# Sums of squares on 32 rows a chunk, and weight-unit loops written out

**Profiler page.** How to read it: one execution, slowest core, us unless ns; L and a number is a source line. 1 busy time by engine, 2 the same in 40 slices (tenths; PEclk the granted TensorE clock), 3 DMA queues, 4 the chain that set the end, 5 groups by cost and what they waited for, 6 DMA issues and landing times.

```text
span 2335.9 us, 33115 instructions
## 1 busy us (share of the span) xinstructions
PE 2240.5 (96%) x12932; PEld 1951.8 (84%) x12932; DVE 1466.3 (63%) x1810; ACT 1014.4 (43%) x1429; POOL 82.2 (4%) x53
## 2 busy tenths in 40 slices
PE   7999999898999999999999999999999999999997
PEld 5787777676787788888899999999999889888886
DVE  6757888989965555654576676225358667732545
ACT  5546665653342555532536544223233465322331
POOL 0000010123000000000200000000000000000000
PEclk9999999999999999999999999999999999999998
DMA  4232223222222122233221122222223112223221
GB/s 155 82 110 82 92 99 103 95 72 72 90 90 90 55 101 96 91 124 144 80 106 37 55 91 90 91 90 90 91 73 107 59 38 84 97 90 106 92 90 54
DMA packets 35666, 207.74 MB, mean 89 GB/s; under 512 B 4930, under 2 KB 6978, under 8 KB 12132
## 3 DMA queue, kind: packets, MB, share of 16 engines
q1 hardware_dynamic: 29280, 194.66, 23.6%
q10 hardware_dynamic: 6276, 11.57, 1.7%
HBM read 204.05 MB, written 2.17 MB: 88 GB/s over the span
## 4 chain that ended last, share of the span: by engine, by line
PE 79%; DVE 12%; DVEq 4%; ACT 3%; issue 1%; ACTq 1%; DMA 0%
PE PS L515 25%; PE PS L517 24%; PE PS L519 24%; DVE vout L1861 4%; DVEq L1854 2%; PE PS L905 1%; DVE wlo L1632 1%; PE PS L931 1%; DVE hres L1730 1%; PE PS L615 1%; DVEq L1729 1%; PE PS L921 1%; ACT whi L1036 1%; DVE rstd L1662 1%; DVE zres L1728 0%
## 5 line engine op out<-in xcount | busy, mean ns | idle before, releaser
L515 PE MATMUL PS<-ahi,whi 128*128 128x512 f32 (+2 forms) x2376 | 736.2, 345 | 14.3 <-DVE xbc L1787 3.5
L517 PE MATMUL PS<-alo,whi 128*128 128x512 f32 (+2 forms) x2376 | 723.0, 339 | 0.0
L519 PE MATMUL PS<-ahi,wlo 128*128 128x512 f32 (+2 forms) x2376 | 721.9, 339 | 0.0
L1632 DVE TENSOR_TENSOR wlo<-raw,whi 128x2048 fp32r<-128x2048 f32 x174 | 398.4, 2290 | 466.4 <-ACT whi L1036 465.4
L1036 ACT ACTIVATE whi<-raw 128x2048 fp32r<-128x2048 f32 x168 | 321.7, 1915 | 644.5 <-PE PS L519 640.3
L515 PEld LDWEIGHTS PS<-ahi,whi 128*128 128x128 f32 x2376 | 416.0, 189 | 77.9 <-issue 28.8
L517 PEld LDWEIGHTS PS<-alo,whi 128*128 128x128 f32 x2376 | 415.4, 189 | 48.2 <-issue 1.7
L519 PEld LDWEIGHTS PS<-ahi,wlo 128*128 128x128 f32 x2376 | 415.0, 189 | 48.6
L515 PE MATMUL PS<-f2hi,whi 128*128 128x264 f32 (+2 forms) x800 | 215.2, 315 | 0.0
L517 PE MATMUL PS<-f2lo,whi 128*128 128x264 f32 (+2 forms) x800 | 215.1, 314 | 0.0
L519 PE MATMUL PS<-f2hi,wlo 128*128 128x264 f32 (+2 forms) x800 | 215.0, 314 | 0.0
(11 more groups left out here) (276 smaller groups left out, 2799.1 us busy)
## 6 DMA issues: line engine op xcount, KB each, us to landing
raw<-weights SPq DMA_DIRECT2D x181, 1024.0 KB, 4.8
acs_b<-acs_rows ACTq DMA_DIRECT2D x34, 256.0 KB, 3.3
const<-const ACTq DMA_DIRECT2D x2, 1232.0 KB, 5.6
x_in<-x_t SPq DMA_DIRECT2D x4, 512.0 KB, 5.1
out_t<-hres SPq DMA_DIRECT2D x16, 128.0 KB, 1.7
cols<-columns SPq DMA_DIRECT2D x1, 385.0 KB, 6.9
const<-const SPq DMA_DIRECT2D x1, 256.0 KB, 6.7
acs_rows<-dtt ACTq DMA_DIRECT2D x1, 64.0 KB
```

The lines of the kernel that those rows point to most:

```text
L515: nc.tensor.matmul(o, wh, h, start=first, stop=False)
L517: nc.tensor.matmul(o, wh, h, start=False, stop=False)
L519: mm = nc.tensor.matmul(out[j], wl, hi[j], start=False, stop=last)
L1632: v.tensor_tensor(wlo[s][:, :], raw[s][:, :], whi[s][:, :].bitcast(F32), ALU.subtract).then_inc(lo_ready, 1)
```

**Starting point.**

| | before |
|---|---|
| median of 3 runs | 2334.6 us (2333.64 to 2336.23) |
| profiled execution | 2337.73 us |
| its span | 2335.9 us |
| TensorE matmul busy | 2240.5 us (96%) |
| VectorE busy | 1466.3 us (63%) |
| ScalarE busy | 1014.4 us (43%) |
| chain that ended last | PE 79%, DVE 12%, DVEq 4%, ACT 3%, issue 1%, ACTq 1% |
| granted TensorE clock, mean | 0.988 |

**Task.**

```python
def layer_norm(x, g, b):
    xf = x.astype(jnp.float32)
    mu = jnp.mean(xf, axis=-1, keepdims=True)
    var = jnp.mean(jnp.square(xf - mu), axis=-1, keepdims=True)
    return ((xf - mu) * lax.rsqrt(var + LN_EPS) * g.astype(jnp.float32)
            + b.astype(jnp.float32)).astype(x.dtype)
...
    h = layer_norm(x, ln_in_g, ln_in_b)
...
    v = jax.nn.silu(layer_norm(v, ln_g, ln_b))
...
        h = layer_norm(DN_ALPHA * h + mix, ln1_g[l], ln1_b[l])
        ffn = conv_ffn(h, w_ffn_up[l], ffn_dw_w[l], ffn_dw_b[l], w_ffn_down[l])
        h = layer_norm(DN_ALPHA * h + ffn, ln2_g[l], ln2_b[l])
```

**Patch.**

`variance` now makes, for each of the four chunks of 128 tokens, a product with 32 columns of ones, each into its own 32 rows of bank 6, so the sums of 512 tokens lie on 128 partitions and 128 columns. Square root and reciprocal work on those 128 columns. A new `spread` has TensorE multiply the result with a column of the identity, repeated 128 times, one product a chunk, which puts the 512 values on all partitions of bank 5; VectorE multiplies from there, in ln2 from a copy that ScalarE makes in `rstd` (`ln_rows`). In the convolution's norm the spread stands between the two tiles of gate_a's unit 3. The dummy products behind the variance go from 30 to 8 and 16 (18 in ln2). And the Fori loops over weight units on TensorE and ScalarE become Python loops, so that each unit has its own instructions with constant addresses and waits.

```diff
--- before.py
+++ after.py
@@ -422,17 +422,6 @@
             for u in range(first, stage.n if end is None else end):
                 body(u // 2, u % 2)
 
-        def unit_loop(eng, stage, body, first=0, end=None):
-
-            end = stage.n if end is None else end
-            pairs = end // 2
-            if pairs > first // 2:
-                with eng.Fori(first // 2, pairs) as i:
-                    for s in range(2):
-                        body(i, s)
-            for u in range(2 * pairs, end):
-                body(u // 2, u % 2)
-
 
         @block.sync
         def _(sp):
@@ -590,7 +579,7 @@
                     if u in hooks:
                         hooks[u]()
                 if straight // 2 < end // 2:
-                    with pe.Fori(straight // 2, end // 2) as i:
+                    for i in range(straight // 2, end // 2):
                         for s in range(2):
                             unit(i, s)
                 if straight < end and end % 2:
@@ -606,17 +595,31 @@
                 pe.wait_ge(ready, KD)
                 nc.tensor.matmul(bank(4), ones, acc1[:, :], start=True, stop=True).then_inc(n["pe"].sem, 1)
 
+            def chunk_sums(squares, first, last):
+
+                for c in range(CHUNKS):
+                    mm = nc.tensor.matmul(PS[32 * c:32 * c + 32, 6 * 512:6 * 512 + P], ones[:, 0:32],
+                                          squares[:, c * P:(c + 1) * P], start=first, stop=last)
+                return mm
+
             def variance(n, pe_odd=True):
 
                 if pe_odd:
                     spin(5)
                     for k in range(KD):
                         after(pe, n["act"], k + 1)
-                        nc.tensor.matmul(bank(6), ones, sq1[k % 2][:, :], start=(k == 0), stop=(k == KD - 1)
-                                         ).then_inc(n["pe"].sem, 1)
+                        chunk_sums(sq1[k % 2], k == 0, k == KD - 1).then_inc(n["pe"].sem, 1)
                 else:
                     after(pe, n["dve"], summed(False))
-                    nc.tensor.matmul(bank(6), ones, acc1[:, :], start=True, stop=True).then_inc(n["pe"].sem, 1)
+                    chunk_sums(acc1, True, True).then_inc(n["pe"].sem, 1)
+
+            def spread(n, pe_odd=True):
+
+                after(pe, n["dve"], summed(pe_odd) + 1)
+                for c in range(CHUNKS):
+                    row = ident[:, 32 * c:32 * c + 1].to_broadcast([P, P])
+                    mm = nc.tensor.matmul(bank(5, P, c * P), row, rstd[:, 0:P], start=True, stop=True)
+                mm.then_inc(n["pe"].sem, 1)
 
             def normed(n):
                 return lambda k: after(pe, n["lo"], k + 1)
@@ -686,7 +689,9 @@
             pe.wait_ge(params_in, 48)
             mean(n_in, xin_ok)
             variance(n_in)
-            spin(30)
+            spin(8)
+            spread(n_in)
+            spin(16)
 
             pair = PLAN["dt"], PLAN["xbc"]
             for stage in pair:
@@ -813,19 +818,22 @@
 
             linear(PLAN["gate_b"], ahi, alo, T, amid={1: group_sums, 2: group_scales})
             linear(PLAN["ssm_out"], yn_hi, yn_lo, T, ready=lambda k: pe.wait_ge(ylo_ok, k + 1), behind=XT // 2)
-            linear(PLAN["gate_a"], ahi, alo, T, hooks={1: conv_mean, 2: conv_variance})
+            linear(PLAN["gate_a"], ahi, alo, T, hooks={1: conv_mean, 2: conv_variance},
+                   amid={3: lambda: spread(n_conv, False)})
             spin(14)
             linear(PLAN["conv_out"], chi, clo, T, ready=normed(n_conv))
             linear(PLAN["w_o"], mixhi, mixlo, T, ready=lambda k: pe.wait_ge(mixlo_ok, k + 1))
             spin(7)
             mean(n_1, r1_ok)
             variance(n_1)
-            spin(30)
+            spin(8)
+            spread(n_1)
+            spin(16)
             linear(PLAN["ffn_up"], ahi, alo, T, ready=normed(n_1), together=4)
 
 
             stage = PLAN["ffn_down"]
-            with pe.Fori(0, KD // 2) as i:
+            for i in range(KD // 2):
                 for t in range(2):
                     hold(pe, psum_free[0], (stage.u0 + 1) // 2 + 2 * i + (t - 1), "pe")
                     for s in range(2):
@@ -841,7 +849,9 @@
             spin(7)
             mean(n_2, r2_ok)
             variance(n_2)
-            spin(30)
+            spin(8)
+            spread(n_2)
+            spin(18)
 
 
             for l, y in enumerate(layers):
@@ -1040,7 +1050,7 @@
                 def unit(i, s):
                     split_next(stage, i, s)
                     body(i, s, stage.slot(s))
-                unit_loop(act, stage, unit, first, end)
+                units(stage, unit, first, end)
 
             def ln_squares(n, src, beside=None, pe_odd=True):
 
@@ -1054,12 +1064,16 @@
 
             def ln_std(n, pe_odd=True):
                 after(act, n["pe"], 1 + KD if pe_odd else 2)
-                nc.scalar.activation(std[:, 0:T], bank(6), ACT.Sqrt, bias=col("eps5", 0), scale=1.0 / D
+                nc.scalar.activation(std[:, 0:P], bank(6, P), ACT.Sqrt, bias=col("eps5", 0), scale=1.0 / D
                                      ).then_inc(n["act"].sem, 1)
+
+            def ln_rows(n):
+                after(act, n["pe"], KD + 2)
+                nc.scalar.activation(rstd[:, 0:T], bank(5), ACT.Copy).then_inc(n["act"].sem, 1)
 
             def ln_out(n, src, g, b, func, dst, hi, tiles=range(KD), pe_odd=True):
                 for k in tiles:
-                    after(act, n["dve"], summed(pe_odd) + k + 1)
+                    after(act, n["dve"], summed(pe_odd) + k + 2)
                     nc.scalar.activation(dst(k), src[:, k * T:(k + 1) * T], func, bias=col(b, k), scale=col(g, k))
                     if hi is not None:
                         drain()
@@ -1366,6 +1380,7 @@
             hview = [hres[:, k * L + META:(k + 1) * L] for k in range(KD)]
             ln_squares(n_2, res2)
             ln_std(n_2)
+            ln_rows(n_2)
             ln_out(n_2, res2, "ln2_g", "ln2_b", ACT.Identity, lambda k: hview[k], None)
 
 
@@ -1567,7 +1582,7 @@
                         root(y["n_mpre"], KD, (stage.slot(1) * 2 + 1) * span.parts, span)
                     for s in range(2):
                         highs(0, s)
-                    with act.Fori(1, stage.n // 2) as i:
+                    for i in range(1, stage.n // 2):
                         for s in range(2):
                             split_next(stage, i, s)
                             relus(i, s, stage.slot(s))
@@ -1643,7 +1658,7 @@
 
                 return v.scalar_tensor_tensor(acc[:, sh:n], ps[:, 0:n - sh], w, acc[:, sh:n], ALU.mult, ALU.add)
 
-            def layer_norm(n, src, hi, lo, each=None, pe_odd=True, units=(), late=None):
+            def layer_norm(n, src, hi, lo, each=None, pe_odd=True, units=(), late=None, rows=None):
                 after(dve, n["pe"], 1)
                 for k in range(KD + 1):
                     if k < KD:
@@ -1659,8 +1674,12 @@
                 for u in units:
                     low_at(u)
                 after(dve, n["act"], KD + 1)
-                v.reciprocal(rstd[:, 0:T], std[:, 0:T])
-                drain()
+                v.reciprocal(rstd[:, 0:P], std[:, 0:P]).then_inc(n["dve"].sem, 1)
+                if rows is None:
+                    after(dve, n["pe"], KD + 2 if pe_odd else 3)
+                    rows = bank(5)
+                else:
+                    after(dve, n["act"], KD + 2)
 
                 def act_low(k):
                     if late and k == late[0]:
@@ -1671,7 +1690,7 @@
 
                 for k in range(KD):
                     t = src[:, k * T:(k + 1) * T]
-                    v.tensor_tensor(t, t, rstd[:, 0:T], ALU.mult).then_inc(n["dve"].sem, 1)
+                    v.tensor_tensor(t, t, rows, ALU.mult).then_inc(n["dve"].sem, 1)
                     if each is not None:
                         each(k)
                     if hi is not None and k >= 2:
@@ -2103,7 +2122,7 @@
                     down_tile(i, t)
             down_tile(KD // 2 - 1, 0)
             down_tile(KD // 2 - 1, 1, True)
-            layer_norm(n_2, res2, None, None, folding(layers[0]["n_pre"], "mix_pre_0"))
+            layer_norm(n_2, res2, None, None, folding(layers[0]["n_pre"], "mix_pre_0"), rows=rstd[:, 0:T])
 
 
             for l, y in enumerate(layers):
```

**Outcome.** About level: a run takes 0.41% less time than it did.

| | before | after |
|---|---|---|
| median | 2335.84 us (2333.4 to 2337.91, 7 runs) | 2326.24 us (2324.47 to 2327.06, 7 runs) |
| ratio | | 0.9959, 95% interval 0.9948 to 0.9970 |
| profiled execution | 2337.73 us, span 2335.9 us | 2326.08 us, span 2324.3 us |

The kernel is 9.6 us faster.

The account below looks back on a forecast made before the run. TensorE was taken to bound the kernel (busy 96% of the span, 79% of the chain). Three norms at 2.7 us make 8.1, less 0.7 and 0.9, plus 2: 8.5 us gained, about 2326 us, range 2318 to 2336.

Parts of the forecast that it names:

- Three of the norms lie on the chain: Input norm, ln1 and ln2: TensorE only turns over dummy products meanwhile, so time saved there shortens the kernel, 2.7 us each.
- Reciprocal and root on 128 columns, less the spread: In each exposed norm: 2.8 us saved, about 1.1 us added by spread and hand-over; 1.7 us left, dummy products holding back 0.3.
- The compact sums: In each exposed norm: four 32-row products overlap, so squares no longer wait for sums; up to 1.8 us, counted as 1.3.
- The input norm gives as much as the others: The input norm was counted like ln1 and ln2, as one of three norms at 2.7 us.
- ln2 gives 2.0 us: In ln2: the 2.7 us of a norm, less 0.7 us for a copy.
- The convolution's norm costs 0.9 us: Spread amid a weight unit, about when the reciprocal was ready before; it costs TensorE 0.9 us.
- Written-out programs give 2 us, through loop edges: Straight programs: issue is 1.5 us of the ffn_up and ffn_down stretch, so loop edges are cheap; whole kernel gains 2 us.
- Longer programs must be fetched: Fetching while TensorE runs at full pace leaves gaps of some 15 us, outweighing the norms: 2341 us; slower given 0.10.

**Why the prediction was right in sum and wrong in its parts.**

The forecast was 2326 us; measured were 2326.24, and that it is met so closely is luck. The forecast was a gain of 8.5 us from 2334.6 us; measured was one of 9.6 us from 2335.84. The main cause of the gain is the norm with compact sums: with the norms changed alone the kernel took 2328.95 us against 2337.2 us, 8.25 us less. The other part is a table load of ScalarE: with all loops written out and the norms as before the kernel took 2333.28 us against 2337.2, 3.9 us less. The two add up to more than the 9.6 us of both together, within their intervals; by the ratios the norms give some 5 us more on top of the written-out loops (0.9981 to 0.9959). The parts one by one:

**Three of the norms lie on the chain (right).** From its mean's product to the first weight product ln1 went from 17.67 to 14.03 us, and the stretch from ln1 to the third unit of ffn_up got shorter by these 3.6 us and by the 1.5 us that came with a table load gone (below).

**Reciprocal and root on 128 columns, less the spread: 1.7 us a norm, less 0.3 for dummy products (right).** In ln1 the root gave 0.33 us, reciprocal and spread together 1.21, and the way from the first multiply to the first weight product got 0.18 longer: 1.36 us for the 1.4 forecast. The 0.18 are the dummy products. Before, TensorE had been idle for 0.69 us when the first normed tile was split, and the first weight product came 0.15 us behind the split; in the kernel after it had not been idle, and the product came 0.34 us behind it. So in ln1 the thirty dummy products of before held up nothing, and making them fewer gave nothing there; no run changed their number alone.

**The compact sums: 1.3 us a norm (mechanism right, too small).** They gave 2.28 us in ln1 and 2.34 us in ln2. Four products onto 32 rows each overlap: 0.43 us for a tile, where one product onto 128 rows took 0.95. The squares then follow each other every 0.62 us instead of every 0.95, and eight times 0.33 is 2.6, of which 2.3 came; the forecast put the most at 1.8 and counted 1.3, and should have taken the whole difference of the two spacings. With the sums made wide again in the new kernel, and the root taken in four pieces for it, ln1 was back at 17.41 us (2.28 of it the sums) and the kernel at 2332.11 us: this is the larger part of the norm's gain. The Trainium skill ("TensorE: Matmul & The Clock Gate", Part 3: Packing small matmuls — row/col tiling) says that tiles of the array with different positions work at the same time; by that the four would take little more than one, and the trace agrees, with eight records of 0.29 us each in 0.43 us together.

**The input norm gives as much as the others, 2.7 us (wrong).** From the mean's product to the first weight product it took 21.80 us before and 20.71 after: 1.1 us. The sums gave 0.8 us (13.24 to 12.46), because ScalarE puts two splits of weights (1.89 us each) between the squares, so the sums did not set their pace. Reciprocal and spread gave 0.2 where ln1 had 1.2, because the eight dummy products ahead of the spread took 3.4 us, not the 2.05 of ln1, so that the spread began at 27.4 us, 1.2 us after the reciprocal was done at 26.2. The records have a granted clock of 1.00 there, but the products took 421 ns each (median) as in the kernel with the norms alone, where the records have 0.50, and not the 275 ns of ln1. The 1.1 us are one comparison of two executions: in the three other kernels with wide sums and ScalarE's loops written out this norm took 22.7 to 23.0 us, as its first sums took 1.06 us a record and not 0.59; why is open. The input norm in the kernel after:

```profile
16.30 1.89 ACT L1036 ACTIVATE whi<-raw 128x2048 fp32r<-128x2048 f32 x1
...
19.14 1.90 ACT L1036 ACTIVATE whi<-raw 128x2048 fp32r<-128x2048 f32 x1
...
24.18 3.41 PE L591 MATMUL PS<-const 128*128 128x128 f32 x16
...
25.26 0.95 DVE L1677 RECIPROCAL rstd<-std 128x128 f32<-128x128 f32 x1 [1.89 <-ACT std L1067]
...
27.42 1.06 PE L621 MATMUL PS<-rstd,const 128*128 128x128 f32 x8
```

**ln2 gives 2.0 us (too small).** It gave 3.3: the sums 2.34, and 0.92 on the way to the first multiply, where the copy of 0.60 us stands. The copy took 0.6 us off the gain, for the 0.7 forecast; it is the sums that were put too small.

**The convolution's norm costs 0.9 us (wrong).** The spread does take about 0.9 us of TensorE in the middle of a weight unit, but from the split of that stage (at 624.67 us before, 623.35 after) to ln1's mean product the kernel took 121.05 us before and 120.77 after. Over all seven kernels it is 121.05 or 121.06 with the norm as it was and 120.77 to 120.82 with the new one, so the change is a gain of 0.3 us. VectorE's first multiply came 22.14 us after that split where it had come after 22.39, the same 0.25 us; that ScalarE and VectorE set the time there is what this suggests, not more.

**Written-out programs give 2 us, through loop edges (size near, mechanism wrong).** This is the step that failed: I read only TensorE's issue gaps, found 1.5 us in the stretch, and called that the worth of it. TensorE's loop edges are worth nothing that can be measured: with ScalarE's loops alone written out the stretch from that split to ln2 took 347.66 us, with TensorE's written out too 347.61. ScalarE's loop in ffn_up held a table load in each iteration ahead of the split, 1.28 us, and in the first iteration TensorE was waiting for that split. With ScalarE's loops alone written out TensorE's pause fell from 3.47 to 1.96 us, the half clock behind it (1.6 us) was gone, and the kernel took 3.05 us less (2334.15 against 2337.2); the trace gives 1.5 + 1.6. With the first pair of ffn_up's units alone written out for ScalarE pause and clock were the same, and the kernel took 5.4 us less (2332.11 against 2337.52). Of the 26 loads that went, only this one shows in the time. The rows for it were there before: a load of 1.28 us ahead of the split and eight products 0.43 us apart. Why the pause shrank by 0.2 us more than the load is not shown.

The load's 1283 ns is also what the Trainium skill has ("ScalarE: Activation LUTs", What ACT_TABLE_LOAD costs). The page adds a drain of about 1380 ns to every switch; here the measurement differs, as the split started 0.02 us behind the load (780.21 + 1.28, then 781.51). That the loads are placed block by block stands in the Trainium skill ("ScalarE activation tables: per-element evaluation and per-set limits", Table sets in the compiler and the runtime). If a loop body counts as a block of its own, which I infer, the 22 loads in the 11 iterations of ffn_up, of which one is left when it is written out, agree with it.

**Longer programs must be fetched (the risk named).** The instruction queue moved 1.69 MB instead of 1.21, and no stretch got longer by more than 0.4 us; the written-out loops by themselves made the kernel faster. The feared 15 us did not come.

Added up by the traces: input norm 1.1, ln1 3.6, ln2 3.3, convolution's norm 0.3 and the table load with its clock dip 3.1 make 11.4 us; the two profiled spans differ by 11.6, the medians by 9.6. The forecast had 6.5 for the norms, where the traces have 8.3, and 2 for the programs, where they have 3.1. Two steps erred one way and one the other: the norms' sums were put too small and the convolution's norm at a loss instead of a gain, the input norm too large. The programs' part came out near its size by another path. What was left between 8.5 and 9.6 us was taken up by the time of before, 1.2 us higher in the second measurement.

**What to carry to other kernels.**

A sum over partitions that is needed as one value per column doesn't have to come out on all 128 rows: written to 32 rows per chunk it was faster on TensorE here (0.43 us a tile for 0.95), and the root and the reciprocal behind it were as short as a chunk, which paid for the four products that spread it again. Before writing out a loop, look for what a loop body repeats on the other engines, table loads above all, and ask which single one stands ahead of a waiting engine. When TensorE pauses, look for products at half clock behind the pause, and add them to it. Before a stretch of one profile is compared with that of another, look whether a clock dip in unchanged code makes the difference.

**What the runs showed of the hardware.**

In ffn_up the granted clock fell behind a pause of 3.47 us and did not behind one of 1.96 us, in all seven profiled executions: twice with the long one (0.50 and 0.52 in the 3.32 us behind it), five times not with the short one. The pause of 2.58 us near 1.82 ms was followed by half the clock in four executions and not in three; the four took 1.0 to 1.6 us longer from the start of the attention layers to the end. Before and the kernel with the first pair written out have the same instructions there, and only before had the dip (0.50 and 1.00 in the 2.78 us behind the pause). So the same instructions can have the dip in one execution and not in the next.

The light sums may bring the clock down by themselves. In the run with the norms alone it was at 0.71 and 0.59 while the dummy products ran in ln1 and ln2; in the kernel after it stayed at 1.00 in both. In the input norm the dummy products behind the compact sums took 421 ns each in both kernels, not 275. Behind wide sums they kept the full pace in all fifteen norms of the other five executions. The compact form leaves TensorE idle between tiles (5.22 us busy of 6.84, where it was 8.79 of 9.12). Against the kernel after, ln1 was 0.6 us longer there (14.62 to 14.03) and ln2 with the way to attention 0.9 (53.25 to 52.32); whether it happens differs from kernel to kernel or run to run, and two profiles can't tell which.

Four roots on 32 partitions each took 0.37 us apiece, as long as one on 128 partitions and the same 128 columns (0.37 us): here the cut across partitions only multiplied the time.
